# One hybrid decoder layer: attention, output projection and feed-forward issued as one chain

## The edit

The stages from attention to feed-forward are issued as one chain (`tail_order`) that every engine walks. The first norm of the second sequence is put into the third and fourth block of the first sequence's feed-forward. The output projection sums all 16 matmuls in one PSUM bank; VectorE multiplies by the gate from there, and the attention norm's scale is applied to `yt` instead. Its weights are loaded in two halves during attention. In the feed-forward ScalarE applies the current token's tap and VectorE the two others, all reading PSUM; the first two columns of a block get a correction from GpSimd (`fcorr`), which also takes the product with the gate from VectorE. The down groups of a block stand between the first ups of the next; `actT` grows from 22 to 28 buffers. The down weights are loaded in 11 pieces between ups of the first block.

```diff
+NACT = 28
...
+LAST_HEAD = {2: [("wu", 0)], 14: [("ra", 0)], 22: [("ra", 1)], 34: [("ra", 2)], 36: [("t", 0)], 39: [("t", 1)]}
+for _j, _k in enumerate((10, 18, 30)):
+    for _i in range(4):
+        LAST_HEAD[_k + _i] = LAST_HEAD.get(_k + _i, []) + [("sa", 4 * _j + _i)]
+        LAST_HEAD[_k + 5 + _i] = LAST_HEAD.get(_k + 5 + _i, []) + [("sc", 4 * _j + _i)]
...
+WDN_AT = {1: (0, 0), 3: (0, 2), 5: (0, 4), 7: (0, 6), 9: (0, 20), 11: (1, 8), 12: (1, 10), 14: (1, 12), 15: (1, 14), 17: (1, 16), 18: (1, 18)}
...
+def tail_order(b, last):
+    for tt in range(16):
+        if tt < 14:
+            yield ("t", tt + 2)
+        for nch in range(2):
+            yield ("o", tt, nch)
+            n = 2 * tt + nch
+            if n < 4:
+                yield ("sa", 12 + n)
+            if n == 4:
+                yield ("ra", 3)
+            if 5 <= n < 9:
+                yield ("sc", 7 + n)
+            if n == 7:
+                yield ("wu", NWU - 1)
+            if nch and tt:
+                yield ("r", tt - 1)
+            q4, k = divmod(n - 11, 8)
+            if q4 >= 0 and k < 4:
+                yield ("nt", 1, q4, 2 * k)
+                yield ("nt", 1, q4, 2 * k + 1)
+    for tb in range(4):
+        for j in range(NJ):
+            idx = tb * NJ + j
+            yield ("u", idx)
+            if idx:
+                yield ("m", idx - 1)
+            if tb < 3 and j in (6, 12, 18):
+                yield ("c", tb, j // 6 - 1)
+            if tb and j == 0:
+                yield ("c", tb - 1, 3)
+            if tb and 1 <= j <= 5:
+                for k in {1: (0,), 2: (1, 2), 3: (3, 4), 4: (5, 6), 5: (7,)}[j]:
+                    yield ("d", tb * 4 - 4 + k // 2, k % 2)
+            if idx == 0:
+                yield ("r", 15)
+            if idx in (3, 4, 5, 6):
+                yield ("nt", 1, 3, 2 * idx - 6)
+                yield ("nt", 1, 3, 2 * idx - 5)
+            if idx in WDN_AT:
+                yield ("wd",) + WDN_AT[idx]
+            if not last:
+                for (xb, xj, x0, nb, nj) in ((2, 7, 0, 2, 12), (2, 15, 4, 3, 7), (3, 8, 8, 3, 13), (3, 16, 12, 4, 0)):
+                    if tb == xb and 0 <= j - xj < 4:
+                        yield ("x", x0 + j - xj)
+                    if tb == nb and 0 <= j - nj < 4:
+                        yield ("nt", 0, x0 // 4, 2 * (j - nj))
+                        yield ("nt", 0, x0 // 4, 2 * (j - nj) + 1)
+    if not last:
+        for k in range(8):
+            yield ("nt", 0, 3, k)
+    yield ("m", 4 * NJ - 1)
+    for k in range(8):
+        yield ("d", 12 + k // 2, k % 2)
...
+    r = Room(YR + 49 * KB)
+    yT = r.ring("yT", 3, [128, 16, 128], BF16)
+    r = Room(YR + 67 * KB)
+    gate_bc = r.one("gate1_bc", [128, 1024])
+    wout = [place(YR, "wout", [128, 8, 1024], BF16), place(YR + 98 * KB + 512, "wout", [128, 8, 1024], BF16)]
+    r = Room(YR + 16 * KB)
+    xn_b = r.ring("xn", 6, [128, 1024])
...
+    r = Room(YR + 98 * KB + 512)
+    agv = r.ring("agv", 2, [128, 2, 512])
+    tb2 = r.ring("tb", 2, [128, 512])
     gate2_bc = r.one("gate2_bc", [128, 1024])
...
+            elif kind == "d":
+                tt, nch = s[1:]
+                tb, i4 = tt // 4, tt % 4
+                e.wait_ge(*d_wdn[0].at(b, 20))
+                e.wait_ge(*d_wdn[1].at(b, 18))
+                u = PS.take("N", "dn", b, tt, nch)
+                e.wait_ge(*u.empty)
+                for j in range(NJ):
+                    e.wait_ge(*f_act.at(b, tb, j))
+                    i = e.mm(u.t[:], actT[:, (tb * NJ + j) % NACT, i4 * 128:(i4 + 1) * 128], wdn[:, j, nch * 512:(nch + 1) * 512],
+                             j == 0, j == NJ - 1)
...
-                    e.wait_ge(*f_head.at(b, idx, gv))
-                    if idx >= 2:
-                        e.wait_ge(*f_mac.at(b, idx - 2, gv, 2))
-                        e.wait_ge(*f_tail.at(b, idx - 2, gv))
-                    e.act(rawf[(j * 2 + gv) % 4][:, 2:514], u.t[:], AF.Copy).then_inc(*u.drained)
-                for gv in range(2):
-                    ch = gv * NJ + j
-                    e.wait_ge(*PS.of("up", b, idx, gv).out)
+                    if tb < 3:
+                        if tb:
+                            e.wait_ge(*f_corr.at(b, tb - 1, corr_part(j)))
+                        e.act(fhalo[:, gv, j, :], u.t[:, 510:512], AF.Copy).then_inc(*f_tail.tick(b, idx, gv))
                     if idx >= 2:
                         e.wait_ge(*f_act.at(b, (idx - 2) // NJ, (idx - 2) % NJ))
-                    e.act(acs_[gv][:], rawf[(j * 2 + gv) % 4][:, 0:512], AF.Identity,
-                          scale=pfm[:, ow + ch * 3:ow + ch * 3 + 1], bias=pfm[:, ob + ch:ob + ch + 1]).then_inc(
+                    e.act(agv[idx % 2][:, gv, :], u.t[:], AF.Identity,
+                          scale=pfm[:, ow + ch * 3 + 2:ow + ch * 3 + 3], bias=pfm[:, ob + ch:ob + ch + 1]).then_inc(
                               *f_acc.tick(b, idx, gv))
-                e.wait_ge(*f_mac.at(b, idx, 0, 2))
-                e.act(ag[j % 2][:], ag[j % 2][:], AF.Silu).then_inc(*f_silu.tick(b, idx))
+            elif kind == "m":
+                e.wait_ge(*PS.of("up", b, c, 0).out)
+                e.act(agv[c % 2][:, 0, :], agv[c % 2][:, 0, :], AF.Silu).then_inc(*f_silu.tick(b, c))
...
+                a = agv[idx % 2]
                 if tb:
-                    e.wait_ge(*PS.of("dn", b, tb * 4 - 1, 1).full)
-                e.tt(actT[:, j, :], ag[j % 2][:], av[j % 2][:], ALU.mult).then_inc(*f_act.tick(b, tb, j))
-            for i4 in range(4):
-                for nch in range(2):
-                    tt = tb * 4 + i4
-                    u = PS.of("dn", b, tt, nch)
-                    e.wait_ge(*u.full)
-                    if tt or nch:
-                        n = tt * 2 + nch
-                        if n >= 4:
-                            e.wait_ge(*f_add.at(b, (n - 4) // 2, (n - 4) % 2))
-                    e.wait_ge(*d_gbc[1].at(b))
-                    e.tt(tb2(tt * 2 + nch), u.t[:], gate2_bc[:, nch * 512:(nch + 1) * 512], ALU.mult).then_inc(*u.drained)
-    def tb2(n):
-        return (ag[0], av[0], ag[1], av[1])[n % 4][:]
+                    e.wait_ge(*f_acc.at(b, idx, 1))
+                    e.wait_ge(*f_corr.at(b, tb - 1, corr_part(j)))
+                    e.tt(a[:, :, 0:2], a[:, :, 0:2], fcorr[:, :, j, :], ALU.add).then_inc(*f_mac.tick(b, idx, 0, 0))
+                    e.wait_ge(*f_mac.at(b, idx, 0, 0))
+                for t in (1, 2):
+                    for gv in range(2):
+                        ch = gv * NJ + j
+                        u = PS.of("up", b, idx, gv)
+                        e.wait_ge(*(f_acc.at(b, idx, gv) if t == 1 else f_mac.at(b, idx, gv, 1)))
+                        e.stt(a[:, gv, t:512], u.t[:, 0:512 - t], pfm[:, ow + ch * 3 + 2 - t:ow + ch * 3 + 3 - t],
+                              a[:, gv, t:512], ALU.mult, ALU.add).then_inc(*(f_mac.tick(b, idx, gv, 1) if t == 1 else u.drained))
...
-                    for t in (1, 2):
-                        if t == 2:
-                            e.wait_ge(*f_mac.at(b, idx, gv, 1))
-                        e.stt(acs_[gv][:], rawf[(j * 2 + gv) % 4][:, t:t + 512], pfm[:, ow + ch * 3 + t:ow + ch * 3 + t + 1],
-                              acs_[gv][:], ALU.mult, ALU.add).then_inc(*f_mac.tick(b, idx, gv, t))
...
+    def pool_tail(e, b):
+        e.wait_ge(*PS.of("s1", b, 7, 3, 15).full)
+        for i in range(1, NWU - 1):
+            wup_issue(e, b, i)
...
+            elif kind == "wd":
+                k = s[2]
+                e.wait_ge(*x1_set.at(b, 15, 1))
+                e.wait_ge(*PS.of("out", b, 15, 1).full)
+                if c:
+                    e.wait_ge(*PS.of("nt", b, 1, 3, 7).full)
+                e.dma(wdn[:, k:k + 2, :], wdn_d[k:k + 2].rearrange("j p c -> p j c")).then_inc(*d_wdn[c].tick(b, k))
+            elif kind == "m":
+                idx = c
+                e.wait_ge(*PS.of("up", b, idx, 1).out)
+                e.wait_ge(*f_silu.at(b, idx))
+                if idx >= NACT:
+                    e.wait_ge(*PS.of("dn", b, (idx - NACT) // NJ * 4 + 3, 1).full)
+                e.tt(actT[:, idx % NACT, :], agv[idx % 2][:, 0, :], agv[idx % 2][:, 1, :], ALU.mult).then_inc(
+                    *f_act.tick(b, idx // NJ, idx % NJ))
...
+    def sp_attn(e, b):
+        e.dma(wout[1][:], scr_w[8:16].rearrange("k p c -> p k c")).then_inc(*d_wout[1].tick(b))
+        e.wait_ge(*PS.of("v", b, 15, 1).full)
+        e.dma(wout[0][:], scr_w[0:8].rearrange("k p c -> p k c")).then_inc(*d_wout[0].tick(b))
+        e.wait_ge(*PS.of("s1", b, 6, 3, 15).full)
         e.dma(gate_bc[:], scr_g[0, b:b + 1, :].partition_broadcast(128)).then_inc(*d_gbc[0].tick(b))
...
+        def rows(q4):
+            for i in range(4):
+                tt = 4 * q4 + i
+                if q4 < 2:
+                    e.wait_ge(*d_y[tt].at(b))
+                else:
+                    e.wait_ge(*PS.of("nt", b + 1, 0, q4 - 2, 7).full)
+                if q4:
```

(171 more changed lines are left out.)

311 lines of the change are left out of this document (142 added, 169 removed).

## The program it belongs to

```python
# D_MODEL 1024, SEQ 2048, 8 attention heads of 128, 16 SSM heads, D_FF 2816
def reference(x, c, ...):
    mod = silu(c) @ w_ada + b_ada
    shift1, scale1, gate1, shift2, scale2, gate2 = split(mod, 6)
    h = rms_norm(x, norm1_g) * (1 + scale1) + shift1
    x = x + gate1 * hybrid_token_mixer(h, ...)
    h = rms_norm(x, norm2_g) * (1 + scale2) + shift2
    x = x + gate2 * conv_ffn(h, w_up, conv_w, conv_b, w_down)
    return x

def hybrid_token_mixer(h, ...):
    q, k, v, z, xbc, dt = split(h @ w_in, ...)
    y_attn = rms_norm(moba_attention(rms_norm(q), rms_norm(k), v), attn_norm_g)
    y_ssm = rms_norm(ssd(silu(causal_dwconv(xbc)), dt) * silu(z), ssm_norm_g)
    return concatenate([y_attn, y_ssm]) @ w_out

def conv_ffn(h, w_up, conv_w, conv_b, w_down):
    u = causal_dwconv(h @ w_up, conv_w, conv_b)     # width 3 along the sequence
    g, val = split(u, 2)
    return (silu(g) * val) @ w_down
```

## Baseline

| | |
|---|---|
| measured time | 3288.41 us median of 3 (3286.84 to 3292.85) |
| profiled execution | 3288.44 us, span 3286.9 us on the slowest core (cores 3259.7 to 3286.9) |
| busy share | PE 78%, PEld 40%, DVE 49%, ACT 53%, POOL 34% |
| mean granted clock, slowest core | 0.903 of full speed |
| chain that ended last | PE 42%, DVE 16%, ACT 13%, issue 12%, DMA 7%, POOL 7% |
| DMA | 236.22 MB in packets, mean 72 GB/s |
| longest DMA piece of the chain between attention and output projection | 35.51 us (first sequence), 34.47 us (second) |

### Its profile

How to read it: one execution, slowest core, us unless ns; L and a number is a source line. 1 busy time by engine, 2 the same in 40 slices (tenths; PEclk the granted TensorE clock), 3 DMA queues, 4 the chain that set the end, 5 groups by cost and what they waited for, 6 DMA issues and landing times.

```text
span 3286.9 us, 52671 instructions; the slowest of 8 cores (3259.7 to 3286.9 us)
## 1 busy us (share of the span) xinstructions
PE 2576.3 (78%) x14824; PEld 1301.3 (40%) x14824; DVE 1623.5 (49%) x2786; ACT 1735.7 (53%) x3102; POOL 1127.3 (34%) x2100
## 2 busy tenths in 40 slices
PE   1157777899968978988964777779998697898897
PEld 1143333355544433433423333335555353343343
DVE  0047776234422255856633777724443124675755
ACT  0346454388883443735534655536888344463643
POOL 1144445011115733433325444511111474343332
PEclk8578888999988989999987888889999898999999
DMA  9652220201025164745624322020001614564652
GB/s 171 201 103 41 40 36 8 39 16 20 8 58 127 47 105 88 131 94 98 116 76 121 50 34 40 15 39 14 14 14 28 147 58 90 97 123 89 110 109 59
DMA packets 78454, 236.22 MB, mean 72 GB/s; under 512 B 9334, under 2 KB 13558, under 8 KB 77146
## 3 DMA queue, kind: packets, MB, share of 16 engines
q0 software_dynamic: 52768, 158.42, 29.4%
q1 hardware_dynamic: 25404, 74.42, 7.0%
HBM read 369.83 MB, written 21.38 MB: 119 GB/s over the span
## 4 chain that ended last, share of the span: by engine, by line
PE 42%; DVE 16%; ACT 13%; issue 12%; DMA 7%; POOL 7%; another core or an unknown queue 1%; ACTq 1%; POOLq 1%; DVEq 1%; SPq 0%
PE ps L114 35%; DVE ag L139 8%; ACT ag L124 5%; PE ps L117 4%; ACT rawf L124 3%; PE ps L121 3%; DMA wof<-w_out 3%; DMA wout<-scr_wout 2%; POOL x L127 2%; POOL xn L136 2%; POOL tb L127 2%; DVE yv L127 1%; DVE acc L139 1%; DMA wv<-w_v 1%; ACT junk L124 1%
## 5 line engine op out<-in xcount | busy, mean ns | idle before, releaser
L114 PE MATMUL ps<-hT,wup 128*128 128x512 bf16 x2816 | 625.5, 381 | 57.8 <-ACT rawf L124 37.3
L114 PEld LDWEIGHTS ps<-hT,wup 128*128 128x128 bf16 x2816 | 270.7, 98 | 411.1 <-issue 99.5
L114 PE MATMUL ps<-wdn,actT 128*128 128x512 bf16 x1408 | 329.0, 396 | 71.1 <-DVE actT L127 71.1
L124 ACT ACTIVATE PT<-ps 128x512 bf16<-128x512 f32 (+3 forms) x640 | 317.0, 529 | 68.7 <-PE ps L114 54.9
L124 ACT ACTIVATE rawf<-ps 128x512 f32<-128x512 f32 x352 | 188.6, 586 | 274.8 <-POOL rawf L143 244.7
L139 DVE SCALAR_TENSOR_TENSOR ag<-rawf,pfm_sb,ag 128x512 f32<-128x512 f32 x352 | 266.5, 757 | 110.2 <-ACT ag L124 91.5
L158 POOL TENSOR_SCALAR_AFFINE_SELECT PT<-PT 128x128 bf16<-128x128 bf16 x256 | 72.2, 292 | 679.2 <-ACT PT L124 675.6
L114 PE MATMUL ps<-hT,wqk 128*128 128x512 bf16 x1024 | 266.3, 384 | 30.6 <-DMA wqk<-w_qk 30.6
L114 PE MATMUL ps<-wout,yT 128*128 128x512 bf16 x1024 | 230.9, 385 | 65.5 <-DMA wout<-scr_wout 65.5
L139 DVE SCALAR_TENSOR_TENSOR av<-rawf,pfm_sb,av 128x512 f32<-128x512 f32 x352 | 263.3, 748 | 19.0 <-DVE av L139 0.9
L143 POOL COPY fhalo<-rawf 128x2 f32<-128x2 f32 x352 | 112.5, 320 | 434.7 <-ACT rawf L124 434.7
(11 more groups left out here) (185 smaller groups left out, 4621.5 us busy)
## 6 DMA issues: line engine op xcount, KB each, us to landing
wup<-w_up POOLq DMA_DIRECT2D x176, 512.0 KB, 6.1
wx<-w_xbc POOLq DMA_DIRECT2D x96, 256.0 KB, 3.8
xt<-x SPq DMA_DIRECT2D x32, 512.0 KB, 4.1
x<-x SPq DMA_DIRECT2D x32, 512.0 KB, 3.7
y<-x SPq DMA_DIRECT2D x32, 512.0 KB, 2.7
wa<-w_ada POOLq DMA_DIRECT2D x6, 2048.0 KB, 25.2
wdn<-w_down POOLq DMA_DIRECT2D x4, 2816.0 KB, 44.8
wof<-w_out SPq DMA_DIRECT2D x16, 512.0 KB, 5.1
```

Of the source, the lines that this page charges most:

```text
L114: return NO_INST if self.h is None else self.h.matmul(out, lhsT=lhsT, rhs=rhs, start=start, stop=stop)
L124: return NO_INST if self.h is None else self.h.activation(out=out, in_=in_, func=func, **kw)
```

## Timing with the edit

The kernel now needs 7.5% less time.

The changed kernel takes 3044.16 and 3045.09 us; against the kernel before the ratio is 0.9253 (95% interval 0.9231 to 0.9275), about 244 us faster than the 3288.41 us measured before. The profiled execution took 3045.09 us.

The account below looks back on a forecast made before the run. Bounds: idle waits between attention and feed-forward, and ups held below TensorE's pace by converting each result. Two sequences at 35 - 6 + 28 + 42 = 99 us, plus 72 - 20 = 52, save 250: 3038 us, placed at 3050, range 3005 to 3110.

Parts of the forecast that it names:

- wait for the output weights: Between attention and output projection: the 35.5 us wait per sequence goes when the weights load during attention, less 6 us given back.
- gap before the ups: Hand-over from output projection to feed-forward: 28 us of the gap before the first up projections go, per sequence.
- output stage: The output projection's own matmuls: the prediction's sum has no term for a gain there.
- norm: Between the first sequence's last downs and the second's first wide work: 72 us go, once, less about 20 us of transposes.
- feed-forward: Blocks two to four fall from 132.2 to near 116 us, the first saves 2; less some 8, 42 us per sequence.
- The loads that were to give back 6 us per sequence: First half of the output weights, sharing queues with the values' weights during attention: estimated cost 6 us per sequence.
- the first block save 2 us: Feed-forward's first block, which also takes in the down weights beside the up weights: saves perhaps 2 us.
- slow relay: Feed-forward's two-buffer relay through GpSimd at 6 us per pair: 176 pairs lose 440 us; chance of slower 0.02.
- slow case: The kernel's time if that relay ran at 6 us per pair: some 220 us net loss, about 3300 us; slower 0.02.

## Review

### Why the prediction was right, and which of its terms were not

**The main cause of the outcome is the inner work of the feed-forward, about 107 of the 244 us.** Before, each pair of up results ran through one closed loop: ScalarE copied it out of PSUM and applied the first tap, VectorE added two taps to each half, ScalarE applied the silu and only then copied the next pair. A pair took 4.1 us, for 3.47 us of matmuls. After the change the taps read PSUM, no copy is made and GpSimd takes the product. With the copies, the old order and VectorE's product put back inside the new chain, the correction of a block's first two columns left out, and the down groups behind the block, a pair again took 4.10 us and the kernel 3167 to 3172 us, 124 us more than the changed kernel; with the down groups alone put behind the block it took 17 us more. So the conversion is worth about 107 us and the place of the down groups 17. The first figure is somewhat uncertain: by the ratios of the two runs to the kernel before (0.9602 with an interval of 0.9543 to 0.9661, and 0.9307) it is 97 us, give or take some 20. How the copies, the order and the product share it, no run shows.

**The handovers come second.** With two meetings of all engines put back per sequence and the weights still early, the kernel lost 57 us; with the loads and the attention norm behind them as well, 68 us. In the first of these two runs TensorE waited 11.8 and 11.2 us until GpSimd, which had issued three loads just before, had met the others, so the 57 us are not the price of a meeting alone. The next norm inside the feed-forward is worth 29 us. 124, 68 and 29 are 221 us. The stretch of output matmuls also shrank by 15 us in each sequence (147.3 to 132.4 us), which no run isolates; it stayed at 132.4 to 133.9 us with the meetings back, so they are not its cause.

The stretches of the two traces divide the 243 us otherwise: the feed-forwards became 90 us shorter, counted without the norm inside them, the stretches from the state-space mixer to the first up 115 us, and the norm between the sequences brought 37 us. The two counts don't contradict each other, for the new feed-forward also took in the loads of the down weights, which cost it 44 us (below).

**The total was right because the errors of the terms cancelled, and that was luck.** 3050 us was predicted and 3044 to 3045 us measured, within 3005 to 3110. For both sequences together the terms were forecast at 59 us (wait for the output weights), 56 (gap before the ups), nothing (output stage), 52 (norm) and 84 (feed-forward); the stretches of the two traces give 22, 63, 30, 37 and 90 us:

- *The wait for the output weights was to bring 35.5 less 6 us per sequence.* This is the step that was mis-sized most. The stretch from attention's first matmul with the values' weights to the first output matmul shrank by 21.9 and 17.7 us, and what lies before it grew by 6.7 and 10.5 us: 22 us net for both, not 59. The first output matmul now follows attention's last by 1.1 us instead of 37.3 us, so the wait did go. But attention itself grew by 14.3 us in the first sequence (370.8 to 385.1 us), a cost that was put at nothing. It comes from what its last head now carries, above all the attention norm: with the norm and the first transposes of the output stage behind a meeting attention took 372.6 us. About half of it is the squares on ScalarE, as TensorE waited 8.5 us for ScalarE's exponentials instead of 1.9. The loads that were to give back 6 us per sequence gave back more: TensorE waited 9.6 and 6.6 us longer for attention's first weights. Nor was the output weight the only thing awaited: with meetings and late loads back, TensorE waited for squares, scales and transposes, and the late loads and the late norm together added only 11 us to the meetings.
- *The gap between the last output and the first up was to lose 28 us.* It fell from 32.4 and 31.0 us to 0.2 us, that is by 32.2 and 30.8 us.
- *No gain was forecast inside the output stage.* It came to 30 us for both sequences. Before, TensorE was busy for 139.1 of 147 us there; afterwards for 134 of 134.
- *The norm of the second sequence was to bring 72 less 20 us.* The gap fell from 72.5 to 9.7 us, and the norm inside costs the feed-forward 25.7 us (512.8 against 487.1 us with the norm out), so 37 us in the stretches and 29 us in the run with it out.
- *The feed-forward was to bring 42 us per sequence.* Without the norm it brought 43.5 us in the first (530.6 to 487.1) and 47.0 in the second (529.5 to 482.5). The reason was right: four taps of 743 ns are 3.0 us, under the 3.47 us of the matmuls. From the first down group to the end, 1728 matmuls took 374.4 us, 0.217 us each, or 114 us for the 528 of a block where 116 were forecast and 132 taken before. But the net hides two larger numbers: about 124 us won by the inner work and the place of the down groups, and some 44 us given back.

**What was given back.** Before, the down weights were loaded during the output stage; now they come in the first block of the feed-forward, beside its up weights. TensorE waited 17.1 and 17.7 us for up weights there, at a DMA share of 1.05. With one of the 11 pieces loaded, those waits were gone, and the two feed-forwards were 22.9 and 20.8 us shorter. The prediction let the first block save 2 us. In the second sequence the first 24 pairs, up to the first down group, took 108.1 us, 4.5 us each; before the change the 22 pairs up to the first down group took 84.3 us, 3.8 us each. So the first block lost some 16 us instead, and blocks two to four made up for it. The Trainium skill's page "DMA: Bandwidth & Descriptors", section "Issuing engines are not separate DMA queues", says that transfers started by different engines run on the same 16 DMA engines and interleave. The trace agrees where two issuers meet: a half of the output weights, issued by SyncE, is loaded beside attention's first weights, issued by GpSimd, and TensorE waited 27.7 us for the latter in the first sequence instead of 18.1 us; with the output weights loaded behind attention it waited 20.0 us.

**The slow relay that was feared did not come.** It was feared that the relay through ScalarE, VectorE and GpSimd with two buffers might take 6 us per pair. In the changed kernel it takes 3.54 us, hardly over TensorE's 3.47. ScalarE's first taps of three pairs in a row, each held by GpSimd's product:

```profile
1308.82 0.78 ACT L124 ACTIVATE agv<-ps,pfm_sb 128x512 f32<-128x512 f32 x1 [0.98 <-POOL actT L127]
...
1312.36 0.78 ACT L124 ACTIVATE agv<-ps,pfm_sb 128x512 f32<-128x512 f32 x1 [1.06 <-POOL actT L127]
...
1315.90 0.78 ACT L124 ACTIVATE agv<-ps,pfm_sb 128x512 f32<-128x512 f32 x1 [1.15 <-POOL actT L127]
```

A near relative of it, with the copies and with VectorE's product behind the next pair's taps, took 5.33 us per pair and 3279 to 3284 us in all. The prediction's sum for the slow case was too low: its 440 us stand against some 20 us that each of the 8 blocks of before took over TensorE's pace (132.2 less 112), which leaves 280 us and not 220. With the 166 us that its other terms save, that is about 3400 us, not 3300.

The Trainium skill's page "VectorE: DVE Perf Modes", section "Rules for kernel authors", leaves the choice for elementwise work on a matmul output: read PSUM directly, or copy to SBUF first if many operations follow. Here three taps per half are not many: VectorE's tap took 743 ns from PSUM and 748 to 757 ns from SBUF, while the copy cost ScalarE 586 ns for each half, inside the loop.

### What to carry to other kernels

Cost a pipeline stage by its closed loop, that is every engine's program order and the buffer that must come free, and not by the busy time of its slowest engine. Nearly the same operations took 4.1, 5.07 or 5.33 us per pair, depending on where the product stood and whether one small correction waited for both halves. When the end of one stage waits for a weight, look what else is on its way before pricing an early load: here 36 us of waiting went, but late loads and a late norm, on top of the meetings, cost only 11 us, as the early ones lengthened attention and the waits at its start. A load moved out of one stage turns up in another: count its DMA time against the stage that receives it.

### What the runs showed that was not expected

- TensorE's granted clock was lower where it waited for weights: a mean of 0.95 of full speed over 100 us in which it was busy for 82, and 1.00 over the same 100 us with all but one piece of the down weights left out, in which it was busy for 98.7.
- A 128x4 addition of 0.16 us on VectorE set the pace of a stage, because it waits for ScalarE's work on both halves before the first tap may start. With it in place the kernel with the copies was as slow as the one before the change (ratio 0.9989 of its time); without it the ratio was 0.9602.
